# Attention of the latents by step over all heads, and a front with nine weight slots

## The chip, the cores and the metric

One core of a Trainium2 chip runs the whole program in one launch. The metric is the device time of an execution in microseconds (us), smaller is better. Engines are named TensorE (PE in the profile, PEld for its weight loads), VectorE (DVE), ScalarE (ACT), GpSimd (POOL) and SyncE (SP). SyncE only issues transfers here; GpSimd issues the gathers of the experts, and ScalarE and GpSimd can issue transfers too.

## The reference, cut to what matters

256 latent tokens `x` and 256 context tokens `ctx`, each 1024 wide and in float32, pass two layers, then a second block of two more layers that works on `x` alone. Every layer of the first block scales and shifts its input by rows made from `c` (the modulation), mixes, and ends with eight-head product-key experts, which gather rows of two tables. Layer 0 mixes with a gated MLP in chunks of 128 tokens (`chunk_mlp`); layer 1 is a gated linear attention in two directions:

```python
def gla_chunked(q, k, v, g, s0):          # chunks of 64 tokens, 4 heads, dk 128, dv 256
    b = jnp.cumsum(g..., axis=2); b_end = b[:, :, -1:]
    q_in, k_in, k_end = q * exp(b), k * exp(-b), k * exp(b_end - b)
    att = tril(einsum('bnihd,bnjhd->bnhij', q_in, k_in));  o_intra = att @ v
    def step(state, inp):                 # over the 4 chunks
        o = einsum('bihd,bhde->bihe', qc, state)
        state = dc[..., None] * state + einsum('bjhd,bjhe->bhde', kc, vc)
    ...
# g = log_sigmoid(gl @ w_gate + bias) / 16, forward from the context's final state, and reversed
# y = group_norm(o_forward + o_backward) * gn_g * silu(r);  out = y @ w_out
```

With four heads and two directions there are eight states, and each has four chunks in a row.

## The kernel before

Tokens lie in four blocks of 128 (0 and 1 are `x`, 2 and 3 `ctx`). The program is written by five classes, one for each engine, which all walk through the same schedule (`write`): in it each step is a method, and an engine for which the step means nothing skips it. So the order of the steps in the schedule is the order of instructions on every engine; generators that run together give one step each in turn, and semaphores hold an engine until what it needs is there. `Slots` are rings of buffers: `take` gives the next one, `emptied` says what must be done before it is filled again, `landing` and `landed` go with its transfers.

- **Weights** come through `W`, five slots of 1 MB (`WRt`). A slab of 1024 x 512 takes two. SyncE issues all loads in the order of the schedule, and waits at each until its slot is empty; what comes later in its queue waits behind. In the same queue stand the bias rows of the modulation (`mod_load`, two buffers `MR`, each free when the row that it held last has been stored by ScalarE in `mod_store`) and rows spread over all partitions (`load_bc`, four buffers `BC`).
- **The front** is `modulation(0, 0, 4)`, that is the slabs 0 to 3 of the modulation weights, `chunk_mlp([2], False)` for block 2, and the beginning of `peer(0)` up to its barrier. In `chunk_mlp` a slab of the input weights is multiplied (`half`), then one slab of modulation weights (4 and following), four times in turn; then VectorE normalizes (`layer_norm`), the slabs 8 and 9 follow (`run(mods)`), then the spatial matmuls, the output projection (`mixer_out`), the norm and the modulation of block 2 (`prepare`), the queries and the first routing. After the barrier the gathers of the experts write to `BIG`, columns 0 to 13312; in the front `BIG` is used only up to column 4096.
- **Experts of layer 0** (`peer(0)`): 32 units of 16 + 16 gathers, with everything for the other blocks and the context's part of layer 1 woven in.
- **The latents' attention** (`gla`) runs alone on the core. After modulation and transposes come the low-rank columns of the gates, then the four gate tiles (`gla_gates`: block by direction, each Abs, Exp and Ln on ScalarE, a product on VectorE, four cumulative-sum matmuls at L1184) woven into the columns of q and k and the rows of v (`projections`), a barrier, and then head by head: `prep` of the next head (exponentials, transposes at L1210, scores at L1218, masks) beside the `chain` of this one. A chain is `intra` (L1230), then for each of four steps and two directions a state matmul (L1241), the read-out matmul of the state before it (L1247) and VectorE's update (L2062). The r rows (`readout`) are woven in, all four blocks of them before the last chain. Sums of read-outs build up in PSUM, two banks for a head (`PO`), each half opened by its own first matmul. Then block 0 is normalized (`group_norm`, `group_scale`, `group_gate`), transposed and multiplied with the output weights; block 1 follows within the experts of layer 1 (`peer(1)`).

## Time and profile before

| | us |
|---|---|
| median of 3 runs | 3480.37 |
| range of the runs | 3479.13 to 3483.76 |
| profiled execution, its own time | 3480.14 |
| its span, first to last instruction | 3478.9 |
| TensorE busy | 2549.1 (73%) |
| VectorE busy | 2062.3 (59%) |
| GpSimd busy | 1520.8 (44%) |
| ScalarE busy | 517.9 (15%) |

Times in the profile count from the span's start. A row of the timeline has start, duration, engine, line, operation, output and inputs with their shapes, and in brackets how long the engine had been idle before it and what released it. A float32 matmul shows as two passes (x2). The granted clock is the share of full speed that TensorE's clock was given, 1.00 for the upper level (2.4 GHz) and 0.50 for the lower one (1.2 GHz).

### The profile page before, as it was taken

How to read it: one execution, taken by the hardware profiler on the slowest of the kernel's cores; microseconds unless marked ns; L12 is line 12 of the kernel's file. 1: busy time of each engine (PE TensorE's matmuls, PEld its weight loads, DVE VectorE, ACT ScalarE, POOL GpSimd, SP SyncE). 2: the span in 40 equal slices, each digit the busy share in tenths (PEclk: the TensorE clock that was granted, in tenths of full speed). 3: DMA queues.
4: the chain of work that ended last, by engine and by line, in shares of the span. 5: the costliest groups of instructions: out<-in, count | busy, mean ns of one | idle time of the engine just before them, and what ended most of it. 6: DMA issues, size and time to landing. Idle time of an engine off the chain costs nothing.

```text
span 3478.9 us, 34897 instructions
## 1 busy us (share of the span) xinstructions
PE 2549.1 (73%) x12824; PEld 1176.5 (34%) x12824; DVE 2062.3 (59%) x5112; ACT 517.9 (15%) x1007; POOL 1520.8 (44%) x1609
## 2 busy tenths in 40 slices
PE   6678976655667877565797575566755898999998
PEld 1233322211112322111343221113312584857665
DVE  0377778745777778876214677778897273222311
ACT  1012001101012112000221110002111121120200
POOL 0056667645766776777200357775567100000000
PEclk8889988888687986766798677877868899999999
DMA  8799999999999999999442699998999766667577
GB/s 308 250 375 406 405 407 397 384 402 400 409 385 387 407 409 378 392 409 409 185 145 77 229 405 409 409 409 329 405 336 382 283 235 255 241 237 243 218 263 257
DMA packets 363159, 1154.24 MB, mean 332 GB/s; under 512 B 33712, under 2 KB 33968, under 8 KB 361964
## 3 DMA queue, kind: packets, MB, share of 16 engines
q0 software_dynamic: 231632, 847.42, 62.2%
q1 hardware_dynamic: 130940, 304.36, 24.1%
q8 instruction: 102, 1.67, 0.2%
q14 instruction: 69, 0.57, 0.0%
q10 hardware_dynamic: 416, 0.23, 0.0%
HBM read 1150.74 MB, written 1.15 MB: 331 GB/s over the span
## 4 chain that ended last, share of the span: by engine, by line
PE 38%; DMA 28%; DVE 25%; POOL 3%; issue 3%; ACT 3%; SPq 0%; DVEq 0%; ACTq 0%; POOLq 0%
DMA BIG<-in_p_v_dram,IDX 14%; DMA BIG<-in_p_u_dram,IDX 10%; DVE BIG L1960 9%; PE PS L1093 7%; PE PS L1159 7%; PE PS L1363 6%; PE PS L1381 6%; POOL BIG L2364 3%; PE PS L1257 2%; DVE SC L2158 2%; PE PS L1351 2%; DMA WR<-in_w_mod_dram 1%; PE PS L1121 1%; DVE I L1884 1%; DVE DG L1979 1%
## 5 line engine op out<-in xcount | busy, mean ns | idle before, releaser
L1159 PE MATMUL PS<-BIG,DG 64*64 64x512 f32 x6144 | 1018.3, 793 | 607.3 <-DMA BIG<-in_p_v_dram,IDX 542.8
L2364 POOL DMA_INDIRECT BIG<-in_p_u_dram,IDX x768 | 738.5, 962 | 889.5 <-ACT SCU L1526 243.1
L1960 DVE CUSTOM_DVE_ANT_0 BIG<-BIG,PS 128x1024 f32<-128x1024 f32 x768 | 928.8, 1215 | 256.9 <-DMA BIG<-in_p_u_dram,IDX 251.6
L2364 POOL DMA_INDIRECT BIG<-in_p_v_dram,IDX x768 | 739.0, 962 | 310.8 <-DVE ACTV L1960 127.5
L1159 PEld LDWEIGHTS PS<-BIG,DG 64*64 64x64 f32 x6144 | 267.1, 164 | 1246.3 <-issue 1044.1
L1093 PE MATMUL PS<-WR,HT 128*128 128x512 f32 x640 | 299.8, 619 | 8.3 <-DMA WR<-in_a_w_in_dram 5.6
L1363 PE MATMUL PS<-HT,WR 128*128 128x128 f32 x2048 | 258.1, 287 | 5.0 <-DVE mv L1808 4.4
L1363 PEld LDWEIGHTS PS<-HT,WR 128*128 128x128 f32 x2048 | 249.0, 202 | 15.3 <-issue 9.2
L1381 PE MATMUL PS<-WR,BIG 128*128 128x512 f32 x512 | 226.3, 597 | 0.0
L1093 PEld LDWEIGHTS PS<-WR,HT 128*128 128x128 f32 x640 | 122.2, 197 | 176.1 <-issue 168.4
L1381 PEld LDWEIGHTS PS<-WR,BIG 128*128 128x128 f32 x512 | 97.1, 192 | 117.5 <-issue 117.2
L1534 ACT ACTIVATE WT<-WT 128x16 f32<-128x16 f32 x48 | 10.3, 216 | 673.1 <-DVE WT L1946 673.1
L2399 POOL DMA_DIRECT2D BIG<-in_dsa_w_dram x20 | 15.0, 755 | 202.4 <-PE PS L1402 103.5
L1080 PE MATMUL PS<-ident,H 128*128 128x128 f32 x152 | 32.2, 377 | 96.8 <-DVE H L1830 59.5
L1121 PE MATMUL PS<-WR,HT 128*128 128x512 f32 x192 | 89.0, 618 | 6.7 <-issue 4.3
L1782 DVE TENSOR_TENSOR MB<-MB,PS 2x512 f32<-2x512 f32 x24 | 16.1, 672 | 112.1 <-PE PS L1059 112.1
L1050 PE MATMUL PS<-WR,scS 128*32 128x512 f32 x384 | 61.9, 743 | 26.2 <-DMA WR<-in_w_mod_dram 26.2
L2281 DVE TENSOR_TENSOR BIG<-BIG 128x512 f32<-128x512 f32 x32 | 22.2, 692 | 97.4 <-ACT BIG L1713 97.0
L1882 DVE MAX8 V<-SCU 128x8 f32<-128x128 f32 x192 | 56.6, 295 | 34.8 <-ACT SCU L1526 24.8
L1788 DVE COPY HT<-PS 128x512 f32<-128x512 f32 x28 | 19.3, 688 | 94.5 <-PE PS L1080 94.5
L1979 DVE TENSOR_TENSOR DG<-twin,ACTV 128x512 f32<-128x512 f32 x96 | 66.7, 695 | 10.2 <-PE PS L1159 2.6
L1257 PE MATMUL PS<-HT,BIG 128*128 128x128 f32 x512 | 65.1, 283 | 9.7 <-DMA BIG<-in_sb_ssm_w_in_dram 9.0
(320 smaller groups left out, 2691.8 us busy)
## 6 DMA issues: line engine op xcount, KB each, us to landing
WR<-in_mlp_w_dram SPq DMA_DIRECT2D x128, 1024.0 KB, 5.3
WR<-in_w_mod_dram SPq DMA_DIRECT2D x48, 1024.0 KB, 12.3
WR<-in_b_w_in_dram SPq DMA_DIRECT2D x18, 1024.0 KB, 8.4
WR<-in_a_w_in_dram SPq DMA_DIRECT2D x16, 1024.0 KB, 11.7
WR<-in_p_w_q_dram SPq DMA_DIRECT2D x16, 1024.0 KB, 9.0
BIG<-in_p_u_dram,IDX POOLq DMA_INDIRECT x768
BIG<-in_p_v_dram,IDX POOLq DMA_INDIRECT x768
BIG<-in_dsa_w_dram POOLq DMA_DIRECT2D x12, 1024.0 KB, 7.5
```

The lines of the kernel that those rows point to most:

```text
L1050: mm = self.e.matmul(ps[32 * k:32 * k + 32, :], m.scS[:, k0 + k, :], w[:, k, :], start=k0 == 0, stop=k0 == 4)
L1093: mm = self.e.matmul(ps[0:p, 0:n], lhs, rhs, start=k == 0, stop=k == kts - 1)
L1121: mm = self.e.matmul(ps, self.HT_of(k, b), m.slab_of(slab, k // 4)[:, k % 4, :], start=k == 0, stop=k == 7)
L1159: mm = self.e.matmul(pv[64 * i:64 * i + 64, 2 * r + n, :], dg[p, :], row[p, n * 512:n * 512 + 512], start=h == 0 and j == 0, stop=h == 7 a ...
L1257: mm = self.e.matmul(ps[:, i * 128:(i + 1) * 128], self.side_of(slab, k, count * 128)[:, i * 128:(i + 1) * 128], rhs(k), start=k == 0, sto ...
L1351: mm = self.e.matmul(ps, lhs(k), self.side_of(slab, k), start=k == 0, stop=k == 7)
L1363: mm = self.e.matmul(ps[:, j * 128:(j + 1) * 128], m.slab_of(slab, k // 4)[:, k % 4, j * 128:(j + 1) * 128], m.HT[:, k, 256:384], start=k ...
L1381: mm = self.e.matmul(ps[:, n, :], m.F[:, k + kk, :], w[:, kk, n * 512:(n + 1) * 512], start=k + kk == 0, stop=k + kk == 31)
L1960: self.e.tensor_tensor_reduce(row, row, xp, 1.0, 0.0, ALU.mult, ALU.add, m.ACTV[:, u % 4, j:j + 1]).then_inc(*self.done("dot", l, u, j))
L1979: self.e.tensor_tensor(m.DG[:, js, :], m.twin[:, :].unsqueeze(1).to_broadcast([128, 8, 64]), m.ACTV[:, u % 4, js].unsqueeze(2).to_broadcas ...
L2158: self.e.tensor_tensor(out, a, b, op).then_inc(*self.done())
L2364: self.e.indirect_dma_start(row, None, m.A[f"p_{table}"], bass.IndirectOffsetOnAxis(ap=m.IDX[:, u % 4, j:j + 1], axis=0)).then_inc(*m.GR.l ...
```

## The change

In the front, weights have nine slots (`WF`): the five, and four in the part of `BIG` that the gathers fill only later. After the barrier of `peer(0)` the old five (`WL`) take over, each of which first waits for what its place in `WF` held last (`heir`, `left`). While `WF` is in use, ScalarE and not SyncE issues the bias rows of the modulation and the rows of `load_bc`. `x` and `ctx` are loaded behind slab 1 of the modulation, and only `modulate` waits for them. The slabs 4 and 5 of the modulation come before the first transposes of `chunk_mlp`, so that 6 to 9 stand behind its four projections.

In the attention, the four gate tiles are made at once (`lat_gates`, two instructions of double width for each function); the columns of q, the four cumulative sums and the columns of k follow one after the other, and the barrier is gone. The preparation of a head treats both directions in one instruction where it can, and each head's stands beside one of the four blocks of v. Then `intra` of all heads, and the recurrence by step: at each step the state matmuls of all heads, then their read-outs, with a block of r behind the first two steps and the other two behind the norm of block 0. Each head's sum lies in one bank, opened by a single first matmul; the statistics of the norm follow each head's read-out. The blank of the masked scores is twice as wide.

```diff
@@ -64,9 +64,16 @@
     def emptied(self, *name):
 
         k = self.place.get(name, 0) - self.n
-        if k < 0 or not self.final:
+        if not self.final:
             return ()
+        if k < 0:
+            return self.heir.left((k + self.n + 1) % self.n) if self.heir else ()
         return self.freed[self.order[k]]
+
+    def left(self, slot):
+
+        last = max(k for k in range(len(self.order)) if k % self.n == slot)
+        return self.freed[self.order[last]]
...
-        self.PO = Slots([PSt[:, 4 + 2 * i:6 + 2 * i, :] for i in range(2)])
+        self.PO = Slots([PSt[:, 4 + i, :].rearrange("p (b n) -> p b n", b=2) for i in range(4)])
+        self.l_gate = [PSt[:, 4 + 2 * b:6 + 2 * b, :] for b in range(2)]
...
-        self.W = Slots([WRt[:, i, :] for i in range(5)], [sem(f"w{i}_landed") for i in range(5)])
+        self.WF = Slots([WRt[:, i, :] for i in range(5)] + [self.BIG[:, 4096 + 2048 * i:6144 + 2048 * i] for i in range(4)],
+                        [sem(f"front{i}_landed") for i in range(9)])
+        self.WL = Slots([WRt[:, i, :] for i in (1, 2, 3, 4, 0)], [sem(f"w{i}_landed") for i in range(5)], self.WF)
+        self.W = self.WF
...
@@ -443,7 +455,10 @@
         use = "late" if late else "early"
         get = self.load_bc
         u, v = (m.u_late, m.v_late) if late else (m.u_early, m.v_early)
+        mods = iter(()) if late else self.modulation(0, 4, 6)
         yield from self.modulated(use, 0, 0, 1, blks, False)
+        for _ in zip(range(2), mods):
+            pass
         yield
...
         gain, shift = ("norm_g", use), ("norm_b", use)
         get(gain, A["a_norm_g"][0], ())
         get(shift, A["a_norm_b"][0], ())
-
-        mods = iter(()) if late else self.modulation(0, 4, 6)
 
...
         self.barrier("peer", l)
         m.PS = m.narrow
+        m.W = m.side = m.WL
         rest, extra, ends = self.prepare_rest(l, order, late), self.others(more), iter(())
...
         self.load_one("wgate lat", m.A["wgate"], 33)
-        gates = self.gla_gates([0, 1], lambda j, b: m.l_bT[:, 4 * j:4 * j + 4, b * 128:(b + 1) * 128],
-                               lambda b: m.l_Y[:, b, :], 1)
-        next(gates)
+        self.lat_gates()
         heads = [(h * 128, 128) for h in range(4)]
 
-        def projections():
-            for i, dst in enumerate((m.l_q, m.l_k)):
-                self.load_slab(("b_in", "lat", i), w, i * 512)
-                yield from beats(4 * i)
-                yield from self.cols_work(("b_in", "lat", i), heads, self.HT_lat, lambda name, h: self.evac(
-                    name, dst[:, h, :], ACT.Copy, by=h % 2), (), 1)
+        def columns_of(i, dst):
+            self.load_slab(("b_in", "lat", i), w, i * 512)
+            run(self.cols_work(("b_in", "lat", i), heads, self.HT_lat, lambda name, h: self.evac(
+                name, dst[:, h, :], ACT.Copy, by=1)))
+
+        def values():
             for n in range(2):
                 self.load_slab(("b_in", "lat", 2 + n), w, 1024 + n * 512)
                 yield from self.rows_work(("b_in", "lat", 2 + n), [0, 1], self.HT_of, lambda name, b: self.evac(
                     name, m.l_v[:, b, n * 512:n * 512 + 512], ACT.Copy, by=b), (), 1)
 
-        run(gates, projections())
-        self.barrier("lat projected")
-
         def readout():
             for n in range(2):
                 self.load_slab(("b_in", "lat", 4 + n), w, 2048 + n * 512)
-                yield from self.rows_work(("b_in", "lat", 4 + n), [0, 1], self.HT_of, lambda name, b: self.evac(
-                    name, m.l_r[:, b, n * 512:n * 512 + 512], ACT.Silu), (), 3)
-
-        def prep(h):
+            for b in range(2):
+                for n in range(2):
+                    slab = ("b_in", "lat", 4 + n)
+                    for part in range(2):
+                        self.mm((slab, b), lambda k, w: (self.HT_of(k, b), w[:, k % 4, 0:512]), slab, part, 8, 128, 512,
+                                (), b == 1)
+                    self.evac((slab, b), m.l_r[:, b, n * 512:n * 512 + 512], ACT.Silu)
+                    yield
+
+        columns_of(0, m.l_q)
+        for b in range(2):
             for j in range(2):
-                self.lat_decay(h, j)
-                yield
-                self.lat_flip(h, j)
-                yield
-                self.lat_scaled(h, j)
-                yield
-                self.lat_scores(h, j)
-                yield
-
-        def chain(h):
+                self.gate_sums(b, j, m.l_Y[:, b, j * 512:(j + 1) * 512],
+                               m.l_bT[:, 4 * j:4 * j + 4, b * 128:(b + 1) * 128], b and j)
+        columns_of(1, m.l_k)
+        vs, rd = values(), readout()
+        for h in range(4):
+            self.lat_decay(h)
+            self.lat_kd(h)
+            self.lat_scaled(h)
+            next(vs)
+            self.lat_flip(h)
+            self.lat_scores(h)
+        run(vs)
+        for h in range(4):
             self.intra(h)
-            yield
-            for n in range(4):
-                for j in range(2):
-                    self.inter(h, j, n)
-                    yield
-            self.read_state(h)
-            yield
-
-        rd = readout()
-        run(prep(0), (next(rd, None) for _ in range(4)))
-        for h in range(4):
-            if h < 3:
-                run(chain(h), prep(h + 1), (next(rd, None) for _ in range(6)))
-            else:
-                run(rd)
-                run(chain(h))
+        for n in range(4):
+            if n < 3:
+                for h in range(4):
+                    self.lat_state(h, n)
+            for h in range(4):
+                self.inter(h, n)
+                if n == 3:
+                    self.read_state(h)
+            if n < 2:
+                next(rd)
         for b in range(2):
             gain, gate = ("gn_g", b), ("mod", "lat", 1, 2, b)
             get = self.fetch if b else self.load_bc
@@ -792,6 +805,8 @@
             self.group_gate(b, gain)
             if b:
                 yield from beats(2)
+            else:
+                run(rd)
             self.flip("Y", b, m.l_Y[:, b, :], m.dve.at("gated Y", b))
...
-        self.wait_ge(m.pool.at("constants"), (m.once["x"], 16), (m.once["ctx"], 16))
+        self.wait_ge(m.pool.at("constants"))
...
+    def lat_gates(self):
+        m = self.m
+        self.wait_ge(m.act.at("evac", ("gate_in", "lat"), 0), m.W.landed("wgate lat"), m.pool.at("tiles", "lat"))
+        w = cut(m.W.of("wgate lat"), 2, 33, 512)
         for b in range(2):
...
+            for j in range(2):
+                mm = self.e.matmul(m.l_gate[b][:, j, :], m.glT[:, b * 128:(b + 1) * 128], w[:, j, :], start=True,
+                                   stop=True)
+            mm.then_inc(*self.done("gates", b))
+        m.W.free(("wgate lat",), self.done.last())
...
+    def lat_state(self, h, n):
+        m = self.m
+        hv = slice(h * 256, (h + 1) * 256)
+        for j in range(2):
+            ps, (b, a) = m.PS.take("lat", h, n, j), LAT_ORDER[j][n]
+            rows = slice(64 * a, 64 * a + 64)
+            self.wait_ge(*m.PS.emptied("lat", h, n, j))
+            self.e.matmul(ps[:, 0:256], m.l_KE[rows, 2 * h + j, b, :], m.l_v[rows, b, hv], start=True,
+                          stop=True).then_inc(*self.done("lat", h, n, j))
+
+    def inter(self, h, n):
+        m, po = self.m, self.m.PO.of("chain", h)
         if n:
-            self.wait_ge(m.dve.at("lat state", h, j, n - 1))
-        state = m.l_SS[:, 3 * j + n - 1, :] if n else m.HT[:, 4 * j + h, 256:512]
-        at = b * 128 + a * 64
-        self.e.matmul(po[rows, b, 0:256], m.l_QI[:, i, at:at + 64], state, start=False, stop=False,
-                      skip_group_check=True).then_inc(*self.done("inter", h, j, n))
+            self.wait_ge(m.dve.at("lat state", h, n - 1))
+        for j in range(2):
+            b, a = LAT_ORDER[j][n]
+            rows, at = slice(64 * a, 64 * a + 64), b * 128 + a * 64
+            state = m.l_SS[h][:, 3 * j + n - 1, :] if n else m.HT[:, 4 * j + h, 256:512]
+            mm = self.e.matmul(po[rows, b, :], m.l_QI[:, 2 * h + j, at:at + 64], state, start=False, stop=False,
+                               skip_group_check=True)
+        mm.then_inc(*self.done("inter", h, n))
...
+    def mod_load(self, l, n):
+        m = self.m
+        if m.W is m.WF:
+            row = m.MR.take(l, n)
+            self.wait_ge(*m.MR.emptied(l, n))
+            self.e.dma_start(row, m.A["b_mod"][l, n * 512:(n + 1) * 512].partition_broadcast(2)).then_inc(
+                *m.MR.landing(l, n))
+
+    def load_bc(self, name, row, after):
+        m = self.m
+        if m.W is m.WF:
+            view = m.BC.take(*name)
+            m.row_from[name] = "dma"
+            self.wait_ge(*after, *m.BC.emptied(*name))
+            self.e.dma_start(view, row.partition_broadcast(128)).then_inc(*m.BC.landing(*name))
+
     def mod_part(self, l, n):
         m = self.m
         part = m.MP.take(l, n)
...
+    def lat_gates(self):
+        m = self.m
+        for b in range(2):
+            self.wait_ge(m.pe.at("gates", b))
+            self.e.activation(m.l_Y[:, b, :].rearrange("p (j n) -> p j n", j=2), m.l_gate[b], ACT.Abs).then_inc(
+                *self.done())
+        for b in range(2):
+            self.wait_ge(self.done.last())
+            self.e.activation(m.l_Y[:, b, :], m.l_Y[:, b, :], ACT.Exp, scale=-1.0).then_inc(*self.done())
+        for b in range(2):
+            self.wait_ge(self.done.last())
+            self.e.activation(m.l_Y[:, b, :], m.l_Y[:, b, :], ACT.Ln, bias=1.0).then_inc(*self.done("softplus", b))
+
+    def lat_decay(self, h):
+        m = self.m
+        bt = m.l_bT2[:, :, h, :]
+        self.wait_ge(m.dve.at("lat decay", h), self.done.last())
+        self.e.activation(m.l_KD, m.l_KD, ACT.Exp).then_inc(*self.done("lat decay", h))
+        self.e.activation(m.l_EB, bt, ACT.Exp).then_inc(*self.done("grow", h))
+        self.e.activation(m.l_EN, bt, ACT.Exp, scale=-1.0).then_inc(*self.done("shrink", h))
+        for j in range(2):
+            b3 = m.l_bT[:, 4 * j + h, :].rearrange("p (c t) -> p c t", t=64)
+            self.e.activation(m.l_dcs[:, 2 * h + j, :], b3[:, :, 0 if j else 63], ACT.Exp).then_inc(
+                *self.done("decays", h))
+
...
-        self.wait_ge(m.row(*scale), self.done.last())
+        self.wait_ge(m.row(*scale), self.done.last(), (m.once["x"], 16), (m.once["ctx"], 16))
```

On VectorE the attention's methods change in the same way: decays of two directions into one tile, then `lat_kd`, `lat_scaled` and `lat_state` over both directions, `bn_stats` moved from `group_norm` to `read_state`. On SyncE `mod_load` and `load_bc` return early while `WF` is in use, and `load_x` is called in `mod_load(0, 1)`.

## Rows read from the trace of the kernel before

**Rows 1.** Stage, its us, busy PE, PEld, DVE, ACT, POOL, clock, DMA share, GB/s.
```profile
0.00:177.60 177.60, 112.25 (x364) 39.67 (x368) 40.22 (x87) 19.85 (x33) 1.31 (x9) 0.85 0.78 281
177.60:1683.00 1505.40, 1043.16 (x5257) 339.95 (x5260) 1098.17 (x2492) 206.16 (x355) 987.06 (x1029) 0.80 1.01 397
...
1699.50:1885.80 186.30, 153.29 (x521) 85.92 (x521) 48.70 (x104) 51.62 (x90) 3.27 (x6) 0.92 0.26 91
```

**Rows 2.** Timeline of SyncE's queue in the front: start, us, what.
```profile
25.01 0.25 SPq L2474 DMA_DIRECT2D MB<-in_b_mod_dram  x1
...
116.56 21.48 SPq L2445 DMA_DIRECT2D WR<-in_p_w_q_dram  x4
138.09 0.51 SPq L2492 DMA_DIRECT2D BC<-in_ln_g_dram  x1
```

**Rows 3.** Chain that ended last, in the front: start, us, what.
```profile
40.48 1.19 DMA modd<-MB
...
75.53 4.26 DMA modd<-MB
...
139.78 9.75 DMA BC<-modd
```

**Rows 4.** Timeline of VectorE and TensorE in the front.
```profile
45.73 1.23 DVE L1827 SCALAR_TENSOR_TENSOR H<-BC,X 128x1024 f32<-128x1024 f32 x1 [5.28 <-DMA BC<-modd]
...
93.57 2.07 PE L1050 MATMUL PS<-WR,scS 128*32 128x512 f32 x16
...
100.81 2.56 DVE L1820 TENSOR_TENSOR BIG<-BIG,BC 128x1024 f32<-128x1024 f32 x2
...
114.48 2.05 PE L1107 MATMUL PS<-BIG,WR 128*128 128x128 f32 x16
...
144.69 1.22 DVE L1820 TENSOR_TENSOR X<-X,BC 128x1024 f32<-128x1024 f32 x1 [2.34 <-DMA BC<-in_ln_g_dram]
146.61 1.23 DVE L1820 TENSOR_TENSOR X<-X,BC 128x1024 f32<-128x1024 f32 x1 [0.70 <-DMA BC<-in_ln_b_dram]
148.23 1.23 DVE L1827 SCALAR_TENSOR_TENSOR H<-BC,X 128x1024 f32<-128x1024 f32 x1 [0.39 <-DMA BC<-modd]
```

**Rows 5.** TensorE's and ScalarE's groups by shape in the attention.
```profile
L1093 PE MATMUL PS<-WR,HT 128*128 128x512 f32 x128 | 56.6, 594 | 0.8 <-issue 0.8
L1093 PE MATMUL PS<-HT,WR 128*128 128x256 f32 x128 | 31.2, 405 | 0.0
L1241 PE MATMUL PS<-BIG 64*128 64x256 f32 x48 | 16.7, 428 | 0.0
L1247 PE MATMUL PS<-BIG 128*64 128x256 f32 x48 | 14.2, 400 | 0.0
...
L1184 PE MATMUL PS<-SC,H 128*128 128x128 f32 x32 | 6.5, 364 | 13.9 <-DVE H L1987 13.9
...
L1247 PE MATMUL PS<-HT,BIG 128*64 128x256 f32 x16 | 5.2, 405 | 0.0
...
L1210 PE MATMUL PS<-ident,BIG 128*128 128x128 f32 x16 | 3.4, 294 | 3.2 <-DVE BIG L2033 3.2
...
L1565 ACT ACT_TABLE_LOAD x4 | 5.1, 1283 | 0.1
...
L1565 ACT ACTIVATE H<-H 128x512 f32<-128x512 f32 x4 | 2.5, 630 | 0.0
```

**Rows 6.** Timeline of the last head's recurrence.
```profile
1869.42 0.70 PE L1241 MATMUL PS<-BIG 64*128 64x256 f32 x2
...
1870.05 0.65 PE L1247 MATMUL PS<-HT,BIG 128*64 128x256 f32 x2
...
1876.06 1.29 PE L1247 MATMUL PS<-BIG 128*64 128x256 f32 x6
```

**Rows 7.** Timeline of the attention's end.
```profile
1885.79 1.97 PE L1080 MATMUL PS<-ident,H 128*128 128x128 f32 x8 [8.44 <-DVE H L2098]
...
1888.58 16.76 PE L1093 MATMUL PS<-WR,HT 128*128 128x512 f32 x32 [0.83 <-issue]
```

208 lines of the change are left out of this document (108 added, 100 removed).

## The prediction

> **What bounds the kernel now.** I read the stages first [rows 1]. The kernel is a chain of stages on one core: a front (0 to 177.6 us) that mixes one block of tokens, the layer-0 experts, the latents' attention (1699.5 to 1885.8), the layer-1 experts, and a tail that the change does not touch. In the layer-0 experts the DMA share is 1.01 at 397 GB/s: the gathers bind there, so a start that is earlier by some us ends that stage earlier by as much. In the front the DMA share is only 0.78 and in the attention 0.26 at 91 GB/s, with TensorE busy 153.29 of 186.3 us: in both, dependencies and order bind, not bandwidth. Nothing else runs beside either, so what is saved there is saved in whole.
>
> Next SyncE's queue in the front [rows 2]. A bias-row load holds it until 25.01 us, since such a row waits for an earlier store, and weights queue behind it. Later four query-weight loads sit 21.48 us in it, waiting for one of five slots, and the layer-norm rows behind them leave at 138.09. The chain that ended last [rows 3] has that row load in it for 9.75 us, and shows what a store of a modulation row costs: 1.19 us with little traffic, 4.26 us with much. The timeline [rows 4] gives the front's skeleton: the last of four projections ends where modulation slab 7 starts, at 93.57; slabs 8 and 9 follow, and the spatial matmuls start only at 114.48. For the attention I read the groups of TensorE and ScalarE by shape [rows 5], the pace of the recurrence [rows 6] and its end [rows 7].
>
> **The change part by part: the front.** Nine slots instead of five let SyncE run ahead; bias rows, broadcast rows and their waits go to ScalarE's queue; x and ctx are loaded behind two slabs; and two modulation slabs (4 and 5) are moved ahead of the first projection, so 6 to 9 ride between the four projections.
>
> (a) The tail of slabs 8 and 9 goes. Now the last projection ends at 93.57 and the spatial matmuls start 20.9 us later. VectorE's layer norm follows the last projection's own slab and ends at 103.37 [rows 4], 9.8 us after it. With no slab left, the spatial matmuls follow it: 9.9 us instead of 20.9, so -11.0.
>
> (b) The four layer-norm and modulation rows of the first experts' block leave ScalarE's queue as soon as their buffers are free, three of them some 20 us early. VectorE's waits for them, 2.34, 0.70 and 0.39 us [rows 4], go: -3.4. The fourth waits for the gate row's buffer, which the last gated add frees; it is needed some 9 us later, and lands in 4.0 to 9.75 us (40.48 + 1.19 to 45.73 in [rows 3, 4]; [rows 3]). Behind it in ScalarE's queue stands only the square root of that norm, which waits for VectorE anyway.
>
> (c) The start. SyncE no longer idles between slab 2 and 3, but the broadcast rows for the first modulate, which landed in 4.0 us on quiet engines, now share them with weights. They may take up to 9.75 us, and the store ahead of them 4.26 instead of 1.19. What SyncE gains pays for part of that: 0 to +6, I take +1.5, since a separate queue should be nearer to the quiet row. Slabs 4 and 5 on TensorE fill its wait for the transposes and cost nothing; if the weights were late, each would cost the 2.07 us of the row at 93.57.
>
> (d) On ScalarE some 20 DMA issues are added, of 0.25 to 0.51 us by the nearest rows [rows 2], about 7 us in 160. Evacuations there wait for TensorE; cover gone, they would cost those 7 us. The 33 weight loads up to the output projection, x, ctx and rows are some 39 MB: at the 397 GB/s of [rows 1] they land by 100 us, and that projection would start near 110, so they are hidden.
>
> Front: -11.0 - 3.4 + 1.5 = -12.9; bounds -6 (start 6 late, rows 3 late) to -16.
>
> **The attention.** (e) The four gate tiles are done at once on ScalarE, with the query columns on TensorE behind them, and their four cumulative sums come after these. TensorE's 13.9 us before these sums [rows 5] go; the gates' own chain (two Abs, two Exp, two Ln of double width, so six times at most 1.26 us, and two table loads of 1.28) is some 10 us and with VectorE's two products still lies under the query columns' 15 (half of the 31.2 us in [rows 5]).
>
> (f) Preparation of a head now deals with both directions per instruction and stands between the value projections. Each block of them is 7 us (a quarter of half the 56.6 us). VectorE's work for a head is 2,560 elements deep, some 3 us at 1.22 for 1,024 [rows 4], and some 2 us of exponentials stand in series with it; so TensorE's 3.2 us ahead of the transposes go. The first head has no earlier block, yet its transposes also stand behind one.
>
> (g) The recurrence runs by step over all heads. Now a state matmul and a read-out matmul alternate: a read-out starts 0.63 us after its state matmul, and the eleven in turn from 1869.42 to 1876.06 take 1.21 a pair, while three read-outs in a row take 1.29, 0.43 each [rows 6]. In all they take 16.7 + 14.2 + 5.2 = 36.1 us [rows 5]. Grouped, 24 states and 32 read-outs cost between 56 x 0.43 = 24 and 36.1; I take 29, nearer the grouped row as most neighbours are alike: -7. VectorE needs 24 updates; four PSUM slots let two heads run ahead, and the other matmuls of a round, and two of the four r blocks, cover it.
>
> (h) The end. After the recurrence TensorE idles 8.44 us [rows 7] while VectorE normalizes. Two r blocks of 7 us each now stand there and take the norm under them; the last evacuation and the final product remain, about 2.4: -6. This moves a wait: r's slabs are held until then, and SyncE's queue stops at them with the output and query weights behind. Two output halves land before, the others within 6 us of the last release; the second pair is needed 10 us after it. So nothing; without that cover 5 us.
>
> (i) Clock: the query and key columns take 31.2 us for 128 passes [rows 5], where passes of the same width run at 0.215 [rows 6], 27.5 in all; the granted clock of the stage is 0.92, so part of it ran at the lower level, beside the gates' idle time, which goes: 0 to -3.7, I take -2. The output projection takes 16.76 us for 32 passes after the idle stretch [rows 7], where 128 take 56.6, or 14.2 for 32 [rows 5]: 0 to -2.6, I take -1.3. The doubled memset lies on GpSimd, off the path. A first-head bubble: +1.
>
> Attention: -13.9 - 3.2 - 7 - 6 - 2 + 1 = -31.1, and -1.3; bounds -21 to -40.
>
> Sum: -12.9 - 31.1 - 1.3 = -45.3. The profiled execution took 3480.14 us (span 3478.9 and 1.2 around it), the runs' median is 3480.37; so 3480.1 - 45.3 = **3435 us**, its own range 3423 to 3447.
>
> **Rivals.** 1. The front gives nothing: the rows from ScalarE land as late as 9.75 us, the slabs are bandwidth-bound, and the start slips by as much as the tail gives. For it: the DMA share is 0.78 on average, near 1 in many stretches. Against: the tail of 20.9 us is order, not bytes. Time 3435 + 13 = 3448.
>
> 2. Only the issue moves: ScalarE's loads land no earlier than SyncE's did, since the same engines carry them, and the 3.4 us stay. For it: 9.75 us to land under load [rows 3]. Against: the rows left only at 138.09, behind 21.48 us of waits [rows 2]. Time 3438.4. The Trainium skill (DMA: Bandwidth & Descriptors, Issuing engines are not separate DMA queues) says that starting transfers from several engines saves only the time it takes to start them; by that rule this rival holds, while the trace speaks against it, as here the queue ahead waits.
>
> 3. The recurrence keeps its pace of 1.2 us a pair (weights change at each matmul, or VectorE's updates hold the four PSUM slots), and the preparation leaves bubbles: the 7 us and some 3 more stay. For it: the 64-row state matmul takes 0.70 alone [rows 6]. Time 3445 (3441 to 3452).
>
> 4. Slower: ScalarE's queue. A bias row waits for the store two slabs back, and behind it stands the evacuation of a slab. If store (4.26), row load (up to 9.75), sum and add took over 11 us, ten slabs would be held by them and not by the 5.3 us that their 2 MB take. To eat 45 us it must reach 20 us for two slabs; the rows add to some 15 at worst. Time then 3490.
>
> 5. More than forecast: grouped matmuls at 0.43 and full clock throughout, 3415.
>
> **How the numbers follow.** Forecast 0.56; rival 1 0.15; rival 2 0.09; rival 3 0.10; rival 4 0.03; rival 5 0.05; and 0.02 for an end within 0.2% (7 us, about what a measurement of this kernel can tell from no change), where rivals 1 and 3 and a lost attention gain meet. So faster 0.95, same 0.02, slower 0.03. The range goes from 3420 (half of rival 5) to 3457 (rivals 1 and 3 together are 3458); left out are rival 4, the even end and the edges, some 0.12.
>
> **What would show it.** Right: spatial matmuls about 10 us after the last projection and near 105; no VectorE wait for layer-norm rows; the first gathers near 165 instead of 177.6; cumulative sums without a wait before them; 56 recurrence matmuls near 29 us; the transposes of the gated rows 155 us after the stage's start instead of 186.3. Wrong: ScalarE waiting on a store with TensorE behind it; VectorE's update ending TensorE's waits; output weights landing after the transposes; or a layer-0 expert stage that grows by what the front gave.

## The result and the profile after

The changed kernel takes 3418.51 us (median of 4 runs, 3412.76 to 3423.37), the kernel before 3482.07 beside it: a ratio of 0.9817 (95% interval 0.9805 to 0.9828), 63.6 us shorter. 45 were forecast, and the time lies just below the stated range. The profiled execution after has a span of 3417.8 us, 61.1 less than before.

Three stages of the kernel after, with the columns of [rows 1]. The first and the third are cut at the same events as there, the first gather and the attention's start and end; the second runs on to the attention's start, 16.5 us beyond the point where that of [rows 1] stops:

```profile
0.00:166.20 166.20, 111.77 (x360) 41.66 (x360) 40.13 (x87) 19.79 (x33) 1.30 (x9) 0.87 0.85 310
166.20:1687.70 1521.50, 1041.19 (x5273) 340.96 (x5272) 1108.56 (x2509) 213.30 (x367) 983.29 (x1029) 0.82 1.01 394
1687.70:1825.00 137.30, 130.53 (x520) 80.48 (x520) 49.59 (x98) 33.42 (x54) 4.55 (x6) 0.96 0.32 109
```

Against [rows 1] the front gave 11.4 us and the attention 49.0 (186.30 to 137.30). The experts gave nothing back: from the first gather to the latents' first transposes they took 1524.2 us, and 1524.5 before. TensorE is busy 130.53 of 137.30 us now: 23 us of its busy time went, and 26 of its idle time. The front's miss is small, the attention's is not.

The front after: pieces of the chain that ended last (start, us, what), and below them rows of TensorE and ScalarE from the timeline.

```profile
30.21 4.30 DMA modd<-MB
34.53 4.39 DMA MB<-in_b_mod_dram
...
44.42 8.06 DMA BC<-modd
```
```profile
35.18 0.60 ACT L1513 ACTIVATE MP<-PS 128x512 f32<-128x512 f32 x1 [4.03 <-DMA modd<-MB]
...
56.58 9.49 PE L1108 MATMUL PS<-WR,HT 128*128 128x512 f32 x16 [0.83 <-ACT HT L1535]
...
88.21 7.13 PE L1108 MATMUL PS<-BIG,HT 128*128 128x512 f32 x16
...
104.99 3.78 PE L1122 MATMUL PS<-BIG,WR 128*128 128x128 f32 x16 [4.20 <-DVE BIG L1888]
...
138.04 1.97 PE L1095 MATMUL PS<-ident,H 128*128 128x128 f32 x8 [10.07 <-DVE H L1898]
```

The last projection ends at 95.34, 1.8 us later than before, but the spatial matmuls follow it by 9.65 us and not by 20.9 [rows 4]. No layer-norm row holds VectorE any more, and the first gather goes at 166.22 instead of 177.67. New is the chain above: the bias row of slab 3 (at 34.53) waits in ScalarE's queue for the store of slab 1 to land (30.21 and 4.30 us), and the evacuation behind it (at 35.18) waits too.

The attention after: TensorE's groups by shape, with the columns of [rows 5].

```profile
L1108 PE MATMUL PS<-WR,HT 128*128 128x512 f32 x128 | 56.4, 595 | 0.0
L1108 PE MATMUL PS<-HT,WR 128*128 128x256 f32 x128 | 28.1, 380 | 0.0
L1271 PE MATMUL PS<-BIG 64*128 64x256 f32 x48 | 11.0, 419 | 0.1
...
L1282 PE MATMUL PS<-BIG 128*64 128x256 f32 x48 | 5.6, 383 | 0.0
...
L1248 PE MATMUL PS<-BIG 128*128 128x128 f32 x32 | 4.2, 275 | 0.0
...
L1199 PE MATMUL PS<-SC,H 128*128 128x128 f32 x32 | 3.7, 275 | 0.0
...
L1238 PE MATMUL PS<-ident,BIG 128*128 128x128 f32 x16 | 2.4, 273 | 0.0
L1282 PE MATMUL PS<-HT,BIG 128*64 128x256 f32 x16 | 1.9, 385 | 0.0
```

The states (L1271) and the read-outs (L1282) take 11.0, 5.6 and 1.9, 18.5 us where [rows 5] have 36.1. No matmul group of these shows a wait for VectorE any more. The states' weight loads still wait for its updates, 12 times and 3.6 us in all, inside the 3.7 us of a step's first row below. The recurrence and the end in the timeline (the first two rows are a step's eight states and eight read-outs, two passes each):

```profile
1776.56 3.73 PE L1271 MATMUL PS<-BIG 64*128 64x256 f32 x16
1780.22 1.95 PE L1282 MATMUL PS<-HT,BIG 128*64 128x256 f32 x16
1782.10 7.13 PE L1108 MATMUL PS<-WR,HT 128*128 128x512 f32 x16
...
1809.00 14.00 PE L1108 MATMUL PS<-WR,HT 128*128 128x512 f32 x32
1825.02 1.09 PE L1095 MATMUL PS<-ident,H 128*128 128x128 f32 x8 [2.02 <-DVE H L2181]
1826.94 16.94 PE L1108 MATMUL PS<-WR,HT 128*128 128x512 f32 x32 [0.83 <-ACT HT L1535]
```

A pass of 256 columns took 0.215 us in [rows 6]; here 16 read-out passes take 1.88 from start to start, 0.118 each. So passes must overlap; which ones, the runs below show.

### The profile page after: what moved, and what is told of

Read it like the earlier page. It is cut to its first block, busy times and chain, and to the rows that moved or that the text cites. A ratio compares the mean times of both kernels' runs of the same rounds, so it can differ in the third digit from the quotient of the medians.

```text
span 3417.8 us, 34839 instructions
## 1 busy us (share of the span) xinstructions
PE 2512.6 (74%) x12824; PEld 1173.2 (34%) x12824; DVE 2061.0 (60%) x5102; ACT 501.0 (15%) x972; POOL 1516.1 (44%) x1609
## 4 chain that ended last, share of the span: by engine, by line
PE 39%; DMA 26%; DVE 25%; POOL 4%; issue 3%; ACT 2%; SPq 0%; DVEq 0%; ACTq 0%; POOLq 0%
DMA BIG<-in_p_v_dram,IDX 13%; DMA BIG<-in_p_u_dram,IDX 11%; DVE BIG L2028 10%; PE PS L1108 8%; PE PS L1174 7%; PE PS L1399 7%; PE PS L1417 6%; POOL BIG L2447 3%; PE PS L1293 2%; PE PS L1387 2%; PE PS L1136 1%; DVE SC L2241 1%; DVE I L1952 1%; DVE DG L2047 1%; DVE V L1950 1%
## 5 line engine op out<-in xcount | busy, mean ns | idle before, releaser
L1174 PE MATMUL PS<-BIG,DG 64*64 64x512 f32 x6144 | 1002.3, 782 | 623.9 <-DMA BIG<-in_p_v_dram,IDX 539.0
L1108 PE MATMUL PS<-WR,HT 128*128 128x512 f32 x600 | 282.8, 622 | 5.2 <-ACT HT L1535 2.5
L1108 PEld LDWEIGHTS PS<-WR,HT 128*128 128x128 f32 x600 | 115.1, 198 | 165.1 <-issue 157.4
L1136 PE MATMUL PS<-WR,HT 128*128 128x512 f32 x168 | 77.2, 613 | 3.1 <-issue 1.7
L1950 DVE MAX8 V<-SCU 128x8 f32<-128x128 f32 x192 | 56.6, 295 | 36.4 <-ACT SCU L1578 27.1
L1293 PEld LDWEIGHTS PS<-HT,BIG 128*128 128x128 f32 x512 | 62.5, 200 | 13.1 <-issue 9.4
```

The source lines that it names most:

```text
L1108: mm = self.e.matmul(ps[0:p, 0:n], lhs, rhs, start=k == 0, stop=k == kts - 1)
L1136: mm = self.e.matmul(ps, self.HT_of(k, b), m.slab_of(slab, k // 4)[:, k % 4, :], start=k == 0, stop=k == 7)
L1174: mm = self.e.matmul(pv[64 * i:64 * i + 64, 2 * r + n, :], dg[p, :], row[p, n * 512:n * 512 + 512], start=h == 0 and j == 0, stop=h == 7 a ...
L1293: mm = self.e.matmul(ps[:, i * 128:(i + 1) * 128], self.side_of(slab, k, count * 128)[:, i * 128:(i + 1) * 128], rhs(k), start=k == 0, sto ...
L1950: e.max(top, sc).then_inc(*self.done())
```

## The experiments

Every run was timed beside the kernel before. The totals also carry the experts' stage and the rest, which differ by several us from one execution to the next without a change there (1522.2 to 1527.3, once 1532.75, and 1588.0 to 1596.8 over the 17 profiles). So the table gives two lengths from each profile as well: "front" ends at the first gather, "attention" goes from the first transposes of the latents to those of the gated rows. Of the attention's length some 2 us hang on the clock at its start: the low-rank columns take 3.61 us or 5.5 to 6.0 for the same passes, whatever the kernel (3.61 at a granted clock of 1.00 in the profile of before, 5.59 at 0.64 in that of the change). The front varies too: that of before took 177.67, 179.88 and 180.91 us in three profiles, that of the change 164.59 to 166.22 in eight.

| kernel | median, us | ratio to before (95%) | front | attention |
|---|---|---|---|---|
| before | 3482.07 | 1 | 177.67 | 183.64 |
| change | 3418.51 | 0.9817 (0.9805 to 0.9828) | 166.22 | 134.63 |
| same_half | 3418.80 | 0.9821 (0.9805 to 0.9837) | 164.73 | 135.19 |
| alternate | 3411.26 | 0.9801 (0.9785 to 0.9818) | 164.59 | 130.27 |
| pairs | 3412.16 | 0.9795 (0.9779 to 0.9811) | 165.91 | 129.91 |
| single | 3427.92 | 0.9839 (0.9822 to 0.9855) | 165.85 | 147.19 |
| before_pairs | 3482.10 | 0.9995 (0.9985 to 1.0006) | 179.88 | 181.15 |
| sums_first | 3424.94 | 0.9836 (0.9820 to 0.9853) | 166.11 | 144.47 |
| attention_only | 3432.24 | 0.9845 (0.9818 to 0.9873) | 180.91 | 134.79 |
| front_only | 3470.58 | 0.9955 (0.9941 to 0.9970) | 168.80 | 185.70 |
| front_whole | 3470.74 | 0.9968 (0.9954 to 0.9982) | 165.98 | 186.04 |
| sync_loads | 3426.25 | 0.9835 (0.9812 to 0.9859) | 172.67 | 132.25 |
| mods_behind | 3424.15 | 0.9827 (0.9806 to 0.9848) | 171.34 | 132.45 |
| five_slots | 3424.19 | 0.9821 (0.9794 to 0.9848) | 169.47 | 132.58 |
| four_rows | 3415.15 | 0.9796 (0.9773 to 0.9820) | 162.88 | 132.43 |
| late_r | 3411.95 | 0.9791 (0.9764 to 0.9818) | 165.29 | 128.08 |
| best | 3399.89 | 0.9753 (0.9730 to 0.9776) | 161.38 | 123.28 |

**Why the recurrence is so fast.** The two directions of a head write opposite halves of the tokens at each step (read-outs: partitions 0 to 63 or 64 to 127) and read opposite halves (states). First the order of the read-outs, **same_half**:

```diff
-            for h in range(4):
-                self.inter(h, n)
+            for half in range(2):
+                for h in range(4):
+                    self.inter(h, n, half)
```

> The changed kernel, but at each step the read-outs of the eight states are ordered by the half of the tokens that they write (all four that write partitions 0 to 63, then all four that write 64 to 127), not by head, so that neighbours write the same half. Theory A (two neighbouring read-outs that write different halves run at the same time; that is why 16 passes take 1.95 us): they lose the overlap, a step's 16 passes take about 3.5 to 3.7 us, the four steps together 6 to 7 us more, and the run is 6 to 7 us longer. Theory B (the pace comes from standing together with their like and not behind a state matmul): 1.95 us a step as now, no change. Theory C (the clock alone): no change.

Timeline of the first step:

```profile
1771.46 3.73 PE L1273 MATMUL PS<-BIG 64*128 64x256 f32 x16
1775.12 2.86 PE L1286 MATMUL PS<-HT,BIG 128*64 128x256 f32 x16
1777.91 7.13 PE L1110 MATMUL PS<-WR,HT 128*128 128x512 f32 x16
```

The read-outs take 2.79 us from start to start instead of 1.88; over the four steps 2.9 us come back, not 6 to 7. Neighbours matter, which speaks against theories B and C, but part of the overlap stays, and why is open. The run's time does not resolve these 2.9 us. Then **alternate**:

```diff
-            if n < 3:
-                for h in range(4):
-                    self.lat_state(h, n)
             for h in range(4):
+                if n < 3:
+                    self.lat_state(h, n)
                 self.inter(h, n)
```

> The changed kernel, but within a step each head's two state matmuls are followed by its two read-outs at once, as a state and its read-out alternated before; the step-wise order over the heads, the single bank of a head and the r blocks stay. Theory A (directions of one head run side by side, both for states and for read-outs): the pairs stay together, so a head and step takes some 0.43 + 0.43 and two changes of kind at up to 0.17, 1.2 us, 12 of them 14.4 and the last read-outs 1.95, against 18.3 us now, in which the states wait for VectorE: 0 to 2 us shorter than now. Theory B (what counts is that neighbours are alike): 0.86 + 0.86 + 0.34 = 2.06 us a head and step, 24.7 + 1.95, 6 to 8 us longer.

```profile
1771.41 0.70 PE L1270 MATMUL PS<-BIG 64*128 64x256 f32 x4
1772.04 0.65 PE L1281 MATMUL PS<-HT,BIG 128*64 128x256 f32 x4
1772.62 0.70 PE L1270 MATMUL PS<-BIG 64*128 64x256 f32 x4
```

This is theory A: a state row lasts 0.63 us to the start of the next and a read-out row 0.58, as in [rows 6], but for four passes and not for two. Both directions go in the time of one. Without the two r blocks the recurrence takes 16.3 us instead of 18.3: standing together with one's like is worth less than the waits for VectorE that it brings. **pairs** takes these waits away:

```diff
-            ps, (b, a) = m.PS.take("lat", h, n, j), LAT_ORDER[j][n]
+            name, (b, a) = ("lat", h // 2, n, j), LAT_ORDER[j][n]
+            ps, half = m.PS.of(*name) if h % 2 else m.PS.take(*name), slice(256 * (h % 2), 256 * (h % 2) + 256)
```

> The changed kernel, but two heads' states of the same direction share one PSUM bank, so that all eight states of a step fit in the four banks and no state matmul waits for VectorE to empty one. In the changed kernel a step's 16 state passes take 3.7 us, and VectorE's updates end the waits between them at one in 0.57 us. Theory A (states on different row halves run side by side, 0.108 us a pass): 1.95 us a step, 1.7 us less in each of three steps, of which the last may lose a part because its read-outs then wait for VectorE: 4 to 5 us shorter. Theory B (0.215 us a pass, whoever stands beside): 16 passes take 3.5 to 3.7 us with or without the wait, under 1 us shorter.

```profile
1776.24 2.00 PE L1272 MATMUL PS<-BIG 64*128 64x256 f32 x16
1778.16 1.95 PE L1283 MATMUL PS<-HT,BIG 128*64 128x256 f32 x16
```

Eight states go in 1.92 us instead of 3.66, so they run side by side too once no weight load waits for VectorE. The recurrence takes 13.7 us. Is the order over all heads needed? **before_pairs** edits only the kernel before:

```diff
                 for j in range(2):
+                    self.lat_state(h, j, n)
+                yield
+                for j in range(2):
                     self.inter(h, j, n)
-                    yield
+                yield
```

> The kernel before with one edit: in the chain of a head, each step issues the state matmuls of both directions one after the other and then both read-outs, where each direction's state and read-out stood together; all else, head by head, as before. Theory A (the two directions of a step lie on different halves of the rows and of the partitions written, and run at the same time when they stand side by side; a state and a read-out took 1.21 us for one direction and would take 1.21 for both): the last head's recurrence of 7.9 us falls to some 4.2, the four heads give 12 to 15 us, and the run is 10 to 15 us shorter than before. Theory B (the order by step over all heads, with many of a kind in a row, is what brings it): under 3 us shorter.

The time shows no change (the interval reaches from 5 us shorter to 2 longer), where 10 to 15 us were expected. The pace came: states and read-outs are busy 23.1 us instead of 36.1. Of these 13 us the trace keeps 4.9: from the first value block (the first row of the timeline below) to the transposes of the gated rows at 1887.86 it takes 113.6 us, where the attention of before takes 118.5 in each of its three profiles. The table hides half of it, as the low-rank columns took 6.00 us here and 3.61 in the profile of before. Two of its heads by stretch (columns as in [rows 1]), and rows of TensorE's timeline:

```profile
1839.50:1856.00 16.50, 13.47 (x58) 6.88 (x56) 7.87 (x20) 6.69 (x14) 0.00 (x0) 0.92 0.38 128
1856.00:1871.20 15.20, 12.61 (x51) 6.77 (x49) 7.25 (x18) 3.50 (x11) 0.00 (x0) 0.72 0.00 0
```
```profile
1774.27 27.63 PE L1096 MATMUL PS<-WR,HT 128*128 128x512 f32 x64
...
1833.90 0.44 PE L1213 MATMUL PS<-ident,BIG 128*128 128x128 f32 x2 [1.48 <-DVE BIG L2040]
```

The next head's preparation stands in the chain, and TensorE now waits longer for it (up to 1.48 us for its transposes instead of 0.53, up to 1.21 for its scores instead of 0.63). In the two stretches the granted clock is 0.92 and 0.72, where the kernel before had 1.00, and `intra` takes 11.1 us over the four heads instead of 8.0. The fourth case is **single**:

```diff
+            for h in range(4):
+                for j in range(2):
+                    if n < 3:
+                        self.lat_state(h, n, j)
+                    self.inter(h, n, j)
```

> The changed kernel with the recurrence by step over all heads and the preparation under the value blocks as changed, but with each direction's state matmul followed by its own read-out, as before; neighbours then never lie on different halves of the same kind. Together with the kernel before in which only the two directions were put side by side (no change in time), it completes the four cases. Theory A (side by side is worth half the recurrence, but only where the preparation does not stand in it): a state and a read-out take 1.21 us again, the 24 states and 32 read-outs some 31 us instead of 18.3, and the run is 11 to 13 us longer than the whole change, so that order and preparation alone keep some 36 of the 49 us. Theory B (the order over the heads is what sped up the recurrence): under 4 us longer.

```profile
1775.82 0.70 PE L1270 MATMUL PS<-BIG 64*128 64x256 f32 x2
1776.44 0.65 PE L1280 MATMUL PS<-HT,BIG 128*64 128x256 f32 x2
1777.02 0.70 PE L1270 MATMUL PS<-BIG 64*128 64x256 f32 x2
```

1.20 us a pair again for one direction; the recurrence takes 30.6 us and the attention 12.6 more than the change, as theory A had it. So of the 49 us, 36.5 come without neighbours side by side, and 12.6 with them; while the preparation stood in the chain, the same neighbours brought 4.9.

**The gates. sums_first**:

```diff
-        columns_of(0, m.l_q)
         for b in range(2):
             for j in range(2):
                 self.gate_sums(...)
+        columns_of(0, m.l_q)
```

> The changed kernel, but the four cumulative sums of the gates stand ahead of the query columns, so that nothing covers the gates' chain on ScalarE and VectorE. If the cover is what brought the gates' term, 9 to 10 us come back (the sums' input is ready some 9.5 us after the gate matmuls end), plus up to 3 us where the clock falls in the idle stretch. If the gain came from the wider instructions and the cover is worth little, under 5 us.

```profile
1713.48 5.35 PE L1199 MATMUL PS<-SC,H 128*128 128x128 f32 x32 [8.20 <-DVE H L2092]
```

The attention takes 9.84 us more: the wait of 8.20, and the sums at a granted clock of 0.69 instead of 1.00, 5.35 us instead of 3.73. The cover is what brings the term.

**The parts.** attention_only restores the front of before, front_whole the attention of before; front_only does so too, but TensorE's first wait still has x and ctx in it:

```diff
 # front_only, TensorE's begin (the change and front_whole: constants alone)
+        self.wait_ge(m.pool.at("constants"), (m.once["x"], 16), (m.once["ctx"], 16))
```

> The changed kernel with the front as it was before (five slots, SyncE's loads, x and ctx first, slabs 8 and 9 behind the projections) and the attention as changed. If the two traces' stages add up (first transposes of the latents to the transposes of the gated rows 183.6 before, 134.6 after; output projection 0.7), 49 to 51 us shorter than before and 11 to 13 us longer than the whole change. If part of the attention's gain hangs on the front, under 46 us.

> The kernel before with the front's part of the change alone (nine slots, ScalarE's loads, x and ctx behind slab 1, slabs 4 and 5 ahead of the projections); the latents' attention as before. If the parts add up as the two traces stand against each other, 11 to 13 us shorter than before, and 48 to 50 us longer than the whole change. If the front's gain is given back in the layer-0 experts, under 5 us shorter than before.

> The front's part of the change alone, TensorE's start without the wait for x and ctx included; the attention as before. If the front's stages add up, the first transposes of the latents come 11 to 13 us sooner and the run is 11 to 14 us shorter than before; the front alone with that wait kept came out 12.7 us shorter with a first projection 3 us later, so 13 to 16 if that later start costs in full, the same 12 to 13 if the experts' stage takes it up.

The attention's length is that of the change (134.79), and 54.7 us less in the medians, with an interval that holds 49. The front of front_whole ends 11.7 us sooner than before. In front_only TensorE starts at 20.45, and 2.8 us of the front's gain go with it, which the totals don't resolve. By these lengths the parts add up: 11.7 and 48.9 for the 60.5 of the whole change.

**The front. sync_loads** gives the rows back to SyncE:

```diff
 # SyncE's mod_load and load_bc; ScalarE's are gone
-        if m.W is m.WF:
-            return
```

> The changed kernel, but SyncE issues the bias rows and the broadcast rows again, in its own queue, between the weights. If the separate queue is what frees the layer-norm rows of the first experts' block, they leave some 20 us later and VectorE waits for them again: 2 to 4 us longer than the changed kernel. If only the issue moved (the transfers share the engines anyway), under 1 us longer. If ScalarE's queue costs more at the start than it gives at the end (its evacuation of slab 3 waits 4 us behind a bias row), up to 3 us shorter.

6.45 us more in the front, most of it at the start (the first projection begins at 62.16, 5.6 later), which the third theory had the other way round. SyncE's queue and TensorE:

```profile
24.13 0.92 SPq L2515 DMA_DIRECT2D BIG<-in_w_mod_dram  x2
31.96 0.25 SPq L2546 DMA_DIRECT2D MB<-in_b_mod_dram  x1
38.53 0.82 SPq L2564 DMA_DIRECT2D BC<-modd  x2
39.40 0.43 SPq L2515 DMA_DIRECT2D BIG<-in_w_mod_dram  x1
...
115.37 2.58 SPq L2564 DMA_DIRECT2D BC<-in_ln_g_dram  x1
```
```profile
47.10 1.94 PE L1065 MATMUL PS<-BIG,scS 128*32 128x512 f32 x8 [10.59 <-DMA BIG<-in_w_mod_dram]
```

The weights wait behind rows that wait for stores. But the layer-norm rows leave at 115.37 from SyncE's queue as well, and VectorE does not wait for them: with nine slots they need no queue of their own. **mods_behind** leaves slabs 4 and 5 where they were, **five_slots** takes the four slots away:

```diff
 # mods_behind
-        for _ in zip(range(2), mods):
-            pass
 # five_slots: self.WF
-        ... + [self.BIG[:, 4096 + 2048 * i:6144 + 2048 * i] for i in range(4)], ... range(9)])
+        ..., [sem(f"front{i}_landed") for i in range(5)])
```

> The changed kernel, but the modulation slabs 4 and 5 are not moved ahead of the first transposes, so that 8 and 9 stand behind the last projection again. By the term of the tail: the spatial matmuls start about 21 us after the last projection instead of 9.7, 9 to 11 us longer. If the nine slots alone had shortened that tail, since the slabs' bytes are there earlier (two slabs with their sums then take some 6 us under the norm): under 4 us longer.

> The changed kernel with the five slots of before in the front too; ScalarE's loads and the order of the slabs stay. If the slots are what lets SyncE run ahead of the projections, each slab of weights waits again for the one five loads back, the last projection ends 5 to 10 us later, and the run is 5 to 10 us longer. If ScalarE's queue did it all (rows no longer behind weights), under 2 us longer.

mods_behind: the spatial matmuls follow the last projection by 17.6 us, 8.0 more than in the change, but the first gather comes only 5.1 us later, between the two theories. The output projection gives back 1.7: it takes 14.0 us at a granted clock of 1.00, and 15.7 at 0.89 in the change, where TensorE idled for more of the time ahead of the spatial matmuls (busy 3.77 of 9.70 us, and 10.18 of 17.60 in mods_behind). five_slots: 3.3 us later, also between its theories; the last projection ends 2.2 us later, and the spatial matmuls still follow it by 9.9 us. In its one profile the experts' stage is 8.6 us longer; whether that belongs to it is open. Nor does VectorE wait for the layer-norm rows here (no wait in brackets):

```profile
136.16 2.55 DVE L1888 TENSOR_TENSOR X<-X,BC 128x1024 f32<-128x1024 f32 x2
```

So these rows come in time with nine slots in SyncE's queue, with five in ScalarE's, and in mods_behind with the old order of the slabs: no single part is needed, and no run has one part alone. **four_rows** repairs the start:

```diff
-        self.MR = Slots([MB[0:2, i, :] for i in range(2)], ...)
+        self.MRF = Slots([MB[0:2, i, :] for i in range(2)] + [self.BIG[0:2, 12288 + 512 * i:12800 + 512 * i] for i in range(2)], ...)
```

> The changed kernel with four buffers instead of two for the bias rows in the front (and a semaphore for each store). Now the bias row of slab 3 leaves ScalarE's queue only at 34.53 us, when the store of slab 1 has landed, and the evacuation of slab 3 stands behind it. If this wait set the start, the bias row lands 5 us earlier, the first projection starts at about 51 to 52 instead of 56.6 us, and 3 to 6 us go. If the start is set by the bytes (x, ctx and weights on the same engines), under 1 us.

```profile
53.88 9.10 PE L1113 MATMUL PS<-WR,HT 128*128 128x512 f32 x16 [0.83 <-ACT HT L1540]
```

The first projection starts 2.7 us sooner, the first gather 3.3 (1.7 ahead of the earliest of the eight fronts of the change): the wait was real.

**Beyond the change. late_r** and **best** (late_r, pairs and four_rows together):

```diff
-                run(rd)
+                next(rd)
...
+                m.W = m.WO
...
-        run(self.prepare(l, order[0], 0))
+        run(self.prepare(l, order[0], 0), self.left)
...
-        self.wait_ge(self.done.last(), m.act.at("evac", ("b_in", "lat", 5), 1))
+        self.wait_ge(self.done.last(), m.act.at("evac", ("b_in", "lat", 5), b))
```

> The changed kernel with one r block of block 1 moved from under the norm to behind the output projection, where TensorE waits 12.4 us for the norm of block 0; the output weights in four slots of their own in the part of BIG that the recurrence leaves free; block 0's gate waits for its own r alone; and ScalarE issues the four rows of the next norm. Now the norm's last product waits 6.8 us for the last r block. Theory A (that wait is TensorE's excess over the norm): the transposes come 6.8 us sooner, and the rows' waits of 1.57 and 0.80 go: 7 to 9 us shorter. Theory B (the output weights, loaded only once the recurrence has ended, take the place of the wait): they land 10 us later, the projection waits, under 5 us shorter.

> The changed kernel with three repairs at once: four buffers for the bias rows in the front, two heads' states in one PSUM bank, and one r block behind the output projection with slots of its own for the output weights. If they add up (3.4 and 4.6 to 6 us measured alone, 7 to 9 expected), 15 to 18 us shorter than the changed kernel. If what the front gives is lost in the layer-0 experts or the r block collides with the next loads, under 11 us.

late_r also lets ScalarE issue the rows of the next norm, and block 0's gate waits for its own r rows alone. Transposes, output projection (from slots that fill only after the recurrence) and then the r block that was moved:

```profile
1816.99 1.09 PE L1104 MATMUL PS<-ident,H 128*128 128x128 f32 x8 [2.15 <-DVE H L2194]
1818.91 16.97 PE L1117 MATMUL PS<-BIG,HT 128*128 128x512 f32 x32 [0.83 <-ACT HT L1548]
1835.72 7.03 PE L1117 MATMUL PS<-WR,HT 128*128 128x512 f32 x16
1845.97 1.97 PE L1104 MATMUL PS<-ident,H 128*128 128x128 f32 x8 [3.23 <-DVE H L1911]
```

The attention is 6.55 us shorter and the next norm another 2.3: theory A. All three together take 3399.89 us, 18.6 less than the change by the medians and 87.0 less than the kernel before beside it, just above the 15 to 18 that were expected.

## Why the prediction was right, and where it failed

The failed step is (g), the recurrence: "Grouped, 24 states and 32 read-outs cost between 56 x 0.43 = 24 and 36.1; I take 29". It took 18.3 (1776.56 to 1809.00 less two r blocks of 7.06). The term was mis-sized at both ends. The 36.1 adds up rows whose ends overlap the next row's start; from start to start the four chains took some 31.7 (an estimate, four times the last head's 7.93), so -13.4 came where -7 stood. And the lower bound was none: the row behind 0.43 [rows 6] has three read-outs of which, by the order of the chunks, the first two write the same half, and the third needs VectorE's update, which ended at 1876.65: it shows no two that could overlap. That the change puts the two directions side by side was in the diff, and that each uses 64 of 128 rows or columns in the shapes of [rows 5] (64*128, 128*64). The Trainium skill (TensorEngine Tiling (Array Packing), Overview and Key Properties) says that such halves work independently, up to twice as fast, and that a change of mode drains the engine. alternate, pairs and single agree: two in the time of one, and some 0.2 us where a state and a read-out follow each other (0.63 for 2 x 0.215).

(f), the preparation, was too small as well. The rows that bound these stretches and the groups that are taken away, before and then after:

```profile
1702.15 1.94 PE L1080 MATMUL PS<-ident,H 128*128 128x128 f32 x8 [4.72 <-DVE H L1830]
...
1767.29 27.63 PE L1093 MATMUL PS<-WR,HT 128*128 128x512 f32 x64
...
L1230 PE MATMUL PS<-BIG 128*128 128x256 f32 x32 | 8.0, 392 | 0.0
...
L1218 PE MATMUL PS<-BIG 128*128 128x128 f32 x32 | 5.6, 297 | 2.1 <-DVE BIG L2042 2.1
```
```profile
1690.39 1.94 PE L1095 MATMUL PS<-ident,H 128*128 128x128 f32 x8 [4.72 <-DVE H L1898]
...
1736.76 7.03 PE L1108 MATMUL PS<-WR,HT 128*128 128x512 f32 x16
...
L1260 PE MATMUL PS<-BIG 128*128 128x256 f32 x32 | 7.1, 379 | 0.0
```

From the end of the key columns to the transposes of the gated rows it was 118.50 us and is 88.26. Take away in both the value and r blocks (56.6 and 56.4), intra (8.0 and 7.1), the recurrence (31.7 and 18.3) and the wait at the end (8.44 and 2.02): 13.8 is left before and 4.4 after for the preparation, 9.3 less where -3.2 and a bubble of +1 stood. How the gain splits between (f) and (g) hangs on the estimate of 31.7; together they gave some 23 us for a forecast of 9. The forecast took one of two waits (the scores' 2.1 was not counted); the rest is by subtraction, and no run shows what made it. before_pairs shows that this term and (g) hang together: alone, the faster pairs kept 4.9 us of 13, the rest going into longer waits and a lower clock.

(e) and (i): from the first transposes to the end of the key columns 65.14 became 46.37, -18.8 for -15.9, though the low-rank columns took 2.0 longer; the four sums alone fell from 6.5 to 3.7. (h): 8.44 became 2.02, -6.4 for -6. What is left is VectorE's gate of block 0, which waits for the last r block of block 1; late_r shows it. The output projection gave nothing (16.94 for 16.76, -1.3 forecast); in the other profiles it varies with the clock.

The front came out as summed, -11.45 for -12.9, in part by luck, as its terms came out otherwise. (a): the spatial matmuls follow the last projection by 9.65 us, as forecast, and moving the two slabs brings 8.0 of the 11.3 us that went (20.9 before); but by mods_behind only 5.1 of them reach the first gather, as the output projection then runs at a lower clock. (b): the waits went, but ScalarE's queue was not needed for it, as the rows also leave in time from SyncE's (sync_loads); nor were the nine slots (five_slots). So rival 2, by which the 3.4 us stay, fell, though the rows need no queue of their own here. What the own queue gives is 6.45 us, most of it at the start, since a queue in order makes the weights wait for what the row ahead waits for. The Trainium skill (DMA: Bandwidth & Descriptors, Issuing engines are not separate DMA queues) has it that a second issuing engine saves only the time to start transfers; the layer-norm rows of sync_loads agree, as VectorE does not wait for them from SyncE's queue either; its start, 5.6 us later, does not. (c): +1.5 forecast, +3.7 at the first projection (56.58 for 52.85), of which the projections give back 2.0; ScalarE's queue has the same fault on a smaller scale, as rival 4 had it, at 4 us and not at 20.

Rival 1 fell (the gathers start 11.45 us sooner and the experts' stage takes 1524.2 us, 1524.5 before), rival 3 too (0.63 and 0.58 us now carry four passes). Rival 5's 3415 is the nearest time, but not by its mechanism: full clock and 0.43 a matmul would have given 24 us for the recurrence.

## What to carry to other kernels

When a matmul uses 64 rows or 64 columns, look at its neighbour before its duration: two of one shape on opposite halves took the time of one here (float32, 256 columns), and a pace read where neighbours couldn't overlap is no lower bound. Halving such a chain paid 4.9 us while another engine's preparation was woven into it, and 12.6 once that had been moved out; check which wait takes its place. A wait in an in-order queue delays all that stands behind it, and a queue of its own (6.45 us here) or spare buffers for what is waited for (3.3 more) buy that back. When a term comes true, take its parts away one at a time: the rows that were to leave in time through a new queue did so through the old one too.

## What the runs showed that was not expected

Read-outs on opposite halves take 0.113 to 0.118 us a pass instead of 0.215 (16 in 1.88 us, 32 in 3.60), and the states 0.120 (16 in 1.92), once no PSUM slot holds them. Ordering the read-outs by half lost only 2.9 of the 6.4 us that full serial work would cost (64 passes at 0.215 are 13.8 us, and they took 7.4). And in the stretch of before_pairs where TensorE waited 0.64, 1.18 and 0.74 us for the preparation, after waits of 1.19 and 1.21, the granted clock was 0.72, so partly at the lower level; in the same stretch of the kernel before, with waits of 0.5 to 0.6 us, it was 1.00.
